# A gated one-hot built on ScalarE from |index − pick| instead of on VectorE and ScalarE together

## What was changed

VectorE makes only the first, plain one-hot, by one instruction a unit instead of two. ScalarE makes the gated one by itself, in two passes of four instructions: first |pick − index| for each of the four tokens, then relu(gate − gate · distance), which is the gate where the distance is zero and zero elsewhere. ScalarE waits for its own first pass (semaphore `away`) before the second. VectorE also writes −gate into a fourth row of IT, once for each tile of tokens. TensorE now waits for both engines, and ScalarE itself waits until the buffer is free (`ohf`), no longer for VectorE (`oheq`).

```diff
-        IT = sb("IT", [P, 3, ND])
+        IT = sb("IT", [P, 4, ND])
...
             def gated_hots(u):
-                act.wait_ge(S("oheq"), u + 1)
+                act.wait_ge(S("itr"), 4 * u // P + 1)
+                if u >= NOH:
+                    act.wait_ge(S("ohf"), u + 1 - NOH)
+                for x in range(4):
+                    col = lambda r: IT[:, r, 4 * u + x:4 * u + x + 1]
+                    ins = nc.scalar.activation(OH[:, u % NOH, 1, x], iota[:], ACT.Abs, bias=col(1), scale=-1.0)
+                ins.then_inc(S("away"), 1)
+                act.wait_ge(S("away"), u + 1)
                 for x in range(4):
                     hot = OH[:, u % NOH, 1, x]
-                    ins = nc.scalar.activation(hot, hot, ACT.Copy, scale=IT[:, 2, 4 * u + x:4 * u + x + 1])
+                    col = lambda r: IT[:, r, 4 * u + x:4 * u + x + 1]
+                    ins = nc.scalar.activation(hot, hot, ACT.Relu, bias=col(2), scale=col(3))
                 ins.then_inc(S("oh1"), 1)
...
             def gate_unit(u):
+                pe.wait_ge(S("oheq"), u + 1)
                 pe.wait_ge(S("oh1"), u + 1)
...
             def pick_rows(t):
-                copy(IT[:, :, c0:c0 + m], PS[...])
+                copy(IT[:, 0:3, c0:c0 + m], PS[...])
+                ts(IT[:, 3, c0:c0 + m], IT[:, 2, c0:c0 + m], -1.0, ALU.mult, sem=S("itr"))
...
             def one_hots(u):
                 if u >= NOH:
                     dve.wait_ge(S("ohf"), u + 1 - NOH)
-                for i in range(2):
-                    ins = dve.tensor_tensor(OH[:, u % NOH, i], bc(iota[:], 1, 4), bc(IT[:, i, 4 * u:4 * u + 4], 2, P), ALU.is_equal)
-                ins.then_inc(S("oheq"), 1)
+                dve.tensor_tensor(OH[:, u % NOH, 0], bc(iota[:], 1, 4), bc(IT[:, 0, 4 * u:4 * u + 4], 2, P),
+                                  ALU.is_equal).then_inc(S("oheq"), 1)
```

More of the change, by code:

```diff
@@ L303, in hybrid_layer @@
         GU = [sb(f"GU{i}", [P, D]) for i in range(NGU - 1)]
-        spare = NCBLK + DT * T - NAX * ND - 3 * ND - 5 * P - (NGU - 1) * D
+        spare = NCBLK + DT * T - NAX * ND - 4 * ND - 5 * P - (NGU - 1) * D
         assert spare >= 0
@@ L2386, in pick_rows @@
                 dve.wait_ge(S("rows"), t)
-                copy(IT[:, :, c0:c0 + m], PS[:, t % 2, 1, 0:3 * P].rearrange("p (a b) -> p a b", a=3)[:, :, 0:m])
+                copy(IT[:, 0:3, c0:c0 + m], PS[:, t % 2, 1, 0:3 * P].rearrange("p (a b) -> p a b", a=3)[:, :, 0:m])
+                ts(IT[:, 3, c0:c0 + m], IT[:, 2, c0:c0 + m], -1.0, ALU.mult, sem=S("itr"))
             def top_part(t, part):
```

## What the kernel has to compute

```python
def block(xb):                                   # 128 tokens at a time
    q = (xb @ w_q).reshape(PK_BLOCK, PK_HEADS, 2, PK_DKEY // 2)
    s1 = einsum('thd,kd->thk', q[:, :, 0], sub_k1)
    s2 = einsum('thd,kd->thk', q[:, :, 1], sub_k2)
    v1, i1 = top_k(s1, 16);  v2, i2 = top_k(s2, 16)
    cand = v1[..., :, None] + v2[..., None, :]            # 16 x 16 sums
    cidx = i1[..., :, None] * 128 + i2[..., None, :]
    top, pos = top_k(cand, 16)
    eidx = take_along_axis(cidx, pos, -1)
    gate = softmax(top, -1)
    act = gelu(einsum('thkd,td->thk', u_tab[eidx], xb))
    return einsum('thk,thkd->td', gate * act, v_tab[eidx])
```

## Where the time went without the edit

| | before |
|---|---|
| median of 3 runs | 2506.59 us (2504.45 to 2517.7) |
| the profiled execution: time, span | 2502.89 us, 2501.2 us |
| busy over the span: PE, VectorE, ScalarE, GpSimd | 94%, 69%, 37%, 28% |
| chain of waits that ends last | PE 60%, VectorE 20%, DMA 11%, ScalarE 3% |
| mean granted TensorE clock | 0.969 of full speed |

### Profiler output for the unedited kernel

The page is one execution under the profiler, slowest core; times in us unless marked ns, Lnnn a source line. Parts: engine busy times, 40 slices in busy tenths (PEclk is TensorE's granted clock), DMA queues, the critical chain, the costliest instruction groups (busy, mean ns, idle before and its releaser), DMA issues.

```text
span 2501.2 us, 41364 instructions
## 1 busy us (share of the span) xinstructions
PE 2346.6 (94%) x16321; PEld 2169.7 (87%) x16321; DVE 1719.0 (69%) x3174; ACT 921.0 (37%) x1590; POOL 697.6 (28%) x999
## 2 busy tenths in 40 slices
PE   7999997879899898899999899999999999999997
PEld 4876777868589887888999899999999999999996
DVE  3647585545734444489799998878775687787876
ACT  2233342220222111221333577777763333333332
POOL 3300310111215553245302212333331132333330
PEclk9988998999989999999999999999999999999999
DMA  5621740124629987678666568999999799999993
GB/s 148 186 78 29 230 131 24 54 64 145 246 89 306 287 289 232 186 235 266 209 219 225 205 221 294 329 327 334 324 328 350 254 347 348 348 339 349 345 346 112
DMA packets 322610, 586.48 MB, mean 234 GB/s; under 512 B 26641, under 2 KB 217121, under 8 KB 321393
## 3 DMA queue, kind: packets, MB, share of 16 engines
q1 hardware_dynamic: 222960, 274.07, 33.6%
q0 software_dynamic: 81024, 282.49, 32.7%
q10 hardware_dynamic: 18432, 27.27, 2.9%
HBM read 455.09 MB, written 128.64 MB: 233 GB/s over the span
## 4 chain that ended last, share of the span: by engine, by line
PE 60%; DVE 20%; DMA 11%; issue 3%; ACT 3%; POOL 2%; ACTq 0%; DVEq 0%; POOLq 0%
PE PS L1127 60%; DMA RAW<-in_uT 3%; DVE LO L2256 3%; DMA GU<-u_rows,EIDX 2%; DVE OH L2403 2%; DMA u_rows<-CBLK 2%; DVE arena L1734 2%; DMA u_rows<-arena 2%; DVE GU L2412 2%; POOL u_rows L555 2%; DVE arena L1773 1%; DMA u_rows<-TQ 1%; ACT HI L1005 1%; DVE arena L1957 1%; DVE arena L1743 1%
## 5 line engine op out<-in xcount | busy, mean ns | idle before, releaser
L1005 ACT ACTIVATE HI<-RAW 128x1024 fp32r<-128x1024 f32 x256 | 270.3, 1056 | 527.6 <-PE PS L1127 469.7
L2256 DVE TENSOR_TENSOR LO<-RAW,HI 128x1024 fp32r<-128x1024 f32 x256 | 312.8, 1223 | 183.3 <-ACT HI L1005 182.3
L1127 PE MATMUL PS<-HT,W 128*128 128x272 f32 (+1 forms) x1536 | 367.0, 399 | 16.3 <-DVE HT L1785 12.5
L1127 PE MATMUL PS<-XH,HI 128*128 128x416 f32 x1024 | 367.0, 358 | 1.5 <-DVE LO L2256 0.9
L1127 PEld LDWEIGHTS PS<-HT,W 128*128 128x128 f32 (+1 forms) x1536 | 286.4, 188 | 90.3 <-issue 18.2
L1127 PE MATMUL PS<-XH,LO 128*128 128x416 f32 x1024 | 361.5, 353 | 0.0
L1127 PE MATMUL PS<-WH,HI 128*128 128x416 f32 x1024 | 360.4, 352 | 0.9 <-DVE WL L2284 0.9
L1127 PE MATMUL PS<-WL,HI 128*128 128x416 f32 x1024 | 359.6, 351 | 0.0
L1127 PE MATMUL PS<-XL,HI 128*128 128x416 f32 x1024 | 359.0, 351 | 0.0
L1127 PE MATMUL PS<-WH,LO 128*128 128x416 f32 x1024 | 357.4, 349 | 0.0
L1127 PE MATMUL PS<-arena 64*64 64x64 f32 (+10 forms) x3864 | 268.8, 256 | 37.8 <-DVE arena L1734 11.2
(11 more groups left out here) (258 smaller groups left out, 3615.4 us busy)
## 6 DMA issues: line engine op xcount, KB each, us to landing
RAW<-in_uT SPq DMA_DIRECT2D x128, 512.0 KB, 5.3
RAW<-in_vT SPq DMA_DIRECT2D x128, 512.0 KB, 6.0
arena<-in_uT POOLq DMA_DIRECT2D x76, 512.0 KB, 5.2
W<-in_w_in SPq DMA_DIRECT2D x58, 512.0 KB, 5.3
u_rows<-arena POOLq DMA_DIRECT2D x216, 128.0 KB, 4.0
table_a<-AX ACTq DMA_DIRECT2D x128, 208.0 KB, 4.6
gate_table<-GST SPq DMA_DIRECT2D x13, 2048.0 KB, 13.4
AIN<-table_a SPq DMA_DIRECT2D x128, 208.0 KB, 6.9
```

The source lines that it names most:

```text
L1005: nc.scalar.activation(HI[:, s % NRING], RAW[:, s % NRING], ACT.Copy).then_inc(S("hi"), 1)
L1127: return nc.tensor.matmul(out, lhsT, rhs, start=first, stop=last)
L2256: dve.tensor_tensor(LO_[:, s % NRING], RAW[:, s % NRING], HI[:, s % NRING].bitcast(F32), ALU.subtract).then_inc(S("lo"), 1)
```

## A guess before measuring

ScalarE was to become the bound of the gate units' stretch: 337.5 + 138 = 476 us, plus 14 and 10 us of waits, makes 500 us at most likely, some 40 us more than before; predicted 2546 us, range 2524 to 2574.

## Measured

The kernel now needs 1.5% more time.

The kernel became slower. The median went from 2505.52 us (2500.67 to 2517.7, 4 runs, one more than in the table of before) to 2544.46 us (2538.38 to 2545.78, 4 runs), a ratio of 1.0146 with a 95% interval of 1.0127 to 1.0165, or 32 to 41 us.

What follows compares the result with a forecast made beforehand.

Steps and rivals of the forecast that it cites:

- The bound: Gate-unit stretch, 450 us: ScalarE, busy 337.5 us, gets 138 us more, needs 476 us and becomes the bound instead of TensorE.
- The size of the second pass: ScalarE's added four instructions a unit: 1.28 us plus about 0.05 us wait, 104 x 1.33 = 138 us.
- The waits on top: ScalarE in the stretch: 13.9 us of waits for RAW remain, and some 10 us where two-unit slots meet shallow rings.
- a DMA wait that "shrinks": Gate-unit stretch: the 500 us at most likely become a little less where the DMA wait shrinks; no separate size given.
- VectorE's relief: Gate-unit stretch: VectorE loses 104 x 0.685 = 71 us, mostly spare time; the gain is at most TensorE's idle 19 us.
- The other side: Waits for VectorE really hold TensorE, Abs is much shorter, stretch falls to 431 us: about 2488 us; faster by over 0.5%: 5%.
- The second products: The second products don't give the loss of some 40 us back, as nothing there was waiting for the gates.

## Looking back

### Why the prediction was right

**The bound.** The prediction held that ScalarE, with 112 us to spare in the 450 us in which the gate units are made, would get 138 us more work and become the bound, that the other engines would then wait for it, and that the time would go from 2507 to some 2546 us. It did, and the time measured is 2544.5 us. The main cause of the loss is ScalarE's full queue: in the stretch it is busy for 487.5 of 494 us after the change, against 341.8 of 456 us before, and TensorE's idle time there rose from 19 to 45 us. The runs bear it out from three sides. With ScalarE's part alone, and VectorE still running two compares a unit, the kernel took 2549.9 us, against 2508.5 us for the kernel before beside it. With the change whole but a constant in place of the column of −gate, 38 us less for ScalarE, it took 2512.8 us, against 2508.5. With the change whole but nearly all copies from PSUM cut to a quarter of their columns, 61 us less for ScalarE, it took 2502.6 us, against 2506.1: no slower than before, though every new pass and wait was there.

**The size of the second pass.** The prediction priced what ScalarE gets in addition at 104 units x 1.33 us = 138 us, for a second pass of four instructions and a wait between the passes. That term had two wrong parts that nearly met. It priced the new relu pass like the scaled copy that it replaces. It isn't: from its first start to the next instruction's start the group of four took 1.56 us where the copy's took 1.18 us (1607.90 to 1609.46 in the trace after, 1611.55 to 1612.73 us in the trace before), and 104 x 0.38 = 40 us of work were missed. The lines, after and then before (start, length, what, how many together):

```profile
1606.61 1.26 ACT L1073 ACTIVATE OH<-iota,IT 128x128 f32<-128x128 f32 x4
1607.90 1.65 ACT L1079 ACTIVATE OH<-OH,IT 128x128 f32<-128x128 f32 x4
1609.46 1.27 ACT L1073 ACTIVATE OH<-iota,IT 128x128 f32<-128x128 f32 x4
```
```profile
1611.55 0.40 ACT L1071 ACTIVATE OH<-OH,IT 128x128 f32<-128x128 f32 x1 [0.45 <-DVE OH L2403]
...
1611.86 0.97 ACT L1071 ACTIVATE OH<-OH,IT 128x128 f32<-128x128 f32 x3
1612.73 1.04 ACT L1005 ACTIVATE HI<-RAW 128x1024 fp32r<-128x1024 f32 x1
```

The cause is the second column operand, not the function: with its scale as a constant the same relu took 388 ns instead of 480. The Abs was priced rightly: some 1.25 us for four (1.28 predicted), and 0.03 us between the passes (0.05 predicted). The two together add about 104 x (1.27 + 0.38) = 172 us, but the busy time rose by only 146 us. Of the 26 us between, some 15 are overlap behind the copies to GST: in the trace after, 71 copies were followed by the Abs of the next pass 0.21 us before their end, where in the trace before ScalarE mostly ran to the end of the copy and then waited for VectorE. The other 11 us weren't traced.

**The waits on top.** The prediction added 24 us of waits that should remain: 14 us for the DMA of RAW and 10 us where two units fall into one slot. They are not there. The stretch after has 494 − 487.5 = 6.5 us in which ScalarE did nothing. The 13.9 us of waits for RAW are gone, which fits a ScalarE that comes to its data later; it wasn't tried apart. The sum 476 + 24 = 500 us was 50 us more than the 450 us of its window; measured with equal margins the stretch grew by 38 us (456 to 494). ScalarE's work was put 8 us too low (138 for 146), its idle time some 17 us too high, and the prediction then took 10 us off for a DMA wait that "shrinks", by no term of its own. That its 40 us of growth met the 39 us measured is partly luck; the mechanism is not.

**VectorE's relief.** The prediction said that 71 us less on VectorE were worth at most TensorE's 19 us of idle time. The 71 us were too many: the two compares of a unit took 1.29 us together and the one 0.685 us, and VectorE's busy time in the stretch fell by 60 us. That changes nothing in the sum. With the relief alone, ScalarE left as it was, the kernel took 2494.5 against 2508.5 us, 8 to 17 us faster, and TensorE was busy for 50.0 of 50 us in the windows from 1453 to 1853 us. Under a full ScalarE even that is not had: putting VectorE's second compare back made the stretch of the products only 4 us longer.

**The other side.** The way to a faster kernel was that the waits for VectorE are what really holds TensorE, that Abs is much shorter, and that the time falls to 2488 us. The first half held: with VectorE's relief alone TensorE's idle time in the stretch fell from 19 to 7 us. The second didn't: Abs took 388 ns, against 391 for the scaled copy, and ScalarE was full.

**Outside the stretch.** The second products gave nothing back, as predicted: 37.3 of the 41.0 us between the profiled spans arose in the stretch, 3.4 us arose behind it and 0.3 us ahead of it.

### What to carry to other kernels

Before work is moved from one engine to another, write each engine's busy time in that stretch, not over the span: here ScalarE was at 37% over the span and at 75% where it counted, and taking 60 us from VectorE's busy time there cost it 146 us. Price small instructions by their operands too: HI, with eight times the columns of an Abs, took only 2.7 times as long (1043 against 388 ns), so most of a small one doesn't go by its columns; relu(gate − distance) with a constant scale gives the same values as relu(gate − gate · distance) for gates from 0 to 1 and whole distances, and made the stretch 32 us shorter, of the 37 lost. And relief moved onto a third queue has to be looked at as a new wait: the copies moved from the full engine to VectorE took 87 us from ScalarE's busy time and gave back 12 us of the kernel's.

### What the runs showed of the hardware

- A column operand (one value for each partition, from a tile) has a price on ScalarE. Over 128x128 in fp32, a relu with bias and scale both as columns took 480 ns and with the scale as a constant 388 ns; an Abs with a column bias took 388 ns, a copy with a column scale 391 ns. The Trainium skill, in "ScalarE: Activation LUTs" (section "What ACT_TABLE_LOAD costs"), says that each such per-partition operand adds about 93 ns; the traces agree for the scale, with 92 ns. The bias was not tried apart.
- ScalarE's instructions overlap. In the trace after HI was followed by the gelu 0.95 us after its start though it lasted 1.04 us, and four relus of 480 ns took 1.65 us. The same section of the Trainium skill gives about 93 ns of overlap back to back, which agrees with the 0.09 us between HI and the gelu; the Abs behind a copy to GST began 0.21 us before the copy's end, which is more.
- The copy from PSUM to GST, which writes its 512 columns scattered (the four tokens side by side), took 1105 ns on ScalarE and 1079 ns on VectorE, more than HI's 1024 columns in a row (1043 ns). A quarter of it took 413 ns, so each further column cost (1105 − 413) / 384 = 1.8 ns. Reading PSUM alone doesn't explain it, since the gelu, which reads 416 columns there, took 495 ns. Whether the scattered write is the cause was not tried.
